# Mixing waits by bank, x in two transfers, plain fp32 attention in halves, and products of ones in two idle places of TensorE

## The chip, the cores and the metric

The kernel runs on the 8 cores of one Trainium2 chip. The cores share nothing while they run: each computes 64 output tokens of the sequence of 512 and repeats the tokens before them that it needs. The metric is device time in microseconds (us), that of the slowest core.

## The reference

It is a decoder of two layers over one sequence of 512 tokens with 1024 features, all in float32. What matters here, cut down:

```python
def sgu_mixer(h, w_in, v_gain, w_s, b_s, w_out):
    z = jax.nn.gelu(h @ w_in, approximate=False)
    u, v = jnp.split(z, 2, axis=-1)
    v = rms_norm(v, v_gain).reshape(B, nc, CHUNK, SGU_GROUPS, SGU_GROUP_DIM)
    s = jnp.einsum('gts,bcsgd->bctgd', jnp.tril(w_s), v) + b_s.T[:, :, None]
    return (u * s.reshape(B, S, SGU_WIDTH)) @ w_out

def reference(...):
    for i in range(2):
        hn = rms_norm(h, mix_norm[i])
        h = h + (sgu_mixer(hn, ...) if i == 0 else swa_mixer(hn, ...))
        h = h + conv_glu_ffn(rms_norm(h, ffn_norm[i]), ...)
```

`swa_mixer` is attention of 16 query heads on 4 key heads over a window of 128 tokens, with normalised queries and keys, a bias by distance and a sink in the softmax. `conv_glu_ffn` projects up to 2 x 2816 features, convolves three tokens, gates and projects down.

## The kernel before, in words

The kernel is one program with an instruction list written by hand for each engine; semaphores set the order between them. All weights come as one **stream** of 200 chunks of 128 x 1024 float32 (512 KB each), loaded by SP's queue (`load`, line 399) into ten raw slots. A raw slot is free again when its chunk has been split, or, for a chunk in `WHOLE`, when TensorE has used it. SP waits in order for that, so a slot that is late holds back every load behind it.

A **split** chunk is turned by ScalarE into a high half (line 574) and by VectorE into the rest (line 825), both in the fast fp32r format, in a ring of five. `advance(to)` on both engines splits ahead of use. TensorE then makes three products for each (high by high, high by low, low by high). A **whole** chunk (`whole_chunk`, line 1295) skips both splits and the ring and is multiplied as plain fp32 straight from its raw slot. Before the change only every fourth chunk of the second up-projection is whole.

The stages, in TensorE's order:
- **Opening and V.** x comes in eight transfers (line 404). ScalarE and VectorE scale and split each tile (lines 582, 835). `value_tile` makes 16 tiles of the gate's v half, one per chunk, 24 products each. Squares of x are summed on GpSimd and VectorE; `sums(0)` and `spread(0)` stand after tiles 0 and 1 and give the norm's row, which VectorE needs to evict a tile (line 910). `turn_values` transposes finished tiles.
- **U and mixing.** 16 tiles of the u half; after tile 4 the spatial products (`spatial`, line 1358) begin, each into one of the banks 4, 5, 6 in turn. Banks 5 and 6 still hold turned values until VectorE has copied them (line 903, `place_values`). Ahead of `spatial(0)` TensorE waits for all twelve copies:

```python
                if g == 4:
                    pe.wait_ge(v_placed, 12)
```

- **Output projection, first FFN.** Not touched.
- **Keys and values, queries, attention, output.** Four chunks of keys and values, 4 + 4 chunks of queries (`C_Q`), 8 of the output projection (`C_WO`). The 16 heads go in two batches of 8, c = 0 and 1. For each batch: the queries are turned (`turn_q`), `scores(c)` fills four banks, VectorE adds the bias (1087), takes the maximum of all eight heads (1095), ScalarE exponentiates (750), VectorE divides (1113), TensorE turns the weights (1484) and multiplies the values (`weigh_values`). Queries, keys, turned weights, values and the result are all split in two halves and multiplied three times. Transposing the weights of batch 0 waits for the bias of batch 1 (`s_biased` 16).
- **Second FFN.** 44 chunks up (eleven rounds f of four chunks, line 1295 for the whole one) and 22 down, for 69 tokens.

## Time and profile before

| | |
|---|---|
| Time, median of 3 runs | 496.28 us (495.82 to 496.95) |
| The profiled execution, its own time | 495.29 us |
| Its span on the slowest core | 493.6 us (the eight cores: 491.0 to 493.6) |
| TensorE busy | 460.7 us, 93% |
| VectorE, ScalarE, GpSimd busy | 393.4, 319.8, 204.7 us |
| HBM read | 110.92 MB, 228 GB/s over the span |

In the profile PE is TensorE's products and PEld its weight loads, DVE is VectorE, ACT ScalarE, POOL GpSimd, SP the engine whose queue issues most transfers. A row of a timeline gives the start, the duration, engine, line and tiles; in brackets the idle time before it and what ended that. A product's duration contains its pipeline, so neighbouring products overlap: the time that one costs is the distance of the starts. PEclk is the share of full clock that TensorE was granted: 1.00 is 2.4 GHz and 0.50 is 1.2 GHz, and a stretch between has both in it. An fp32 product without a split shows as two instructions.

### The profile page before, as it was taken

Reading aid. Unit: us, or ns where it says so; the run is one execution under the profiler, and the core shown is the slowest. Engines: PE = TensorE matmul, PEld = TensorE weight load, DVE = VectorE, ACT = ScalarE, POOL = GpSimd, SP = SyncE. Lnnn points to the kernel's source line nnn. Section 1 sums busy time; section 2 is a strip of 40 time slices with the busy share of each in tenths; the row PEclk is TensorE's granted clock in tenths of the full one; section 3 lists DMA queues with packets and bytes.
Section 4 is the critical chain, followed back from the end, with each engine's and each line's share of the span. In section 5 each row is a group of like instructions: output and inputs, shape, how many; then the busy total and the mean of one; then the engine's idle time right before and its main releaser. Section 6 shows DMA issues by size and latency. Waiting matters only on the chain. (4 is left out here: it accounts for less than half of the span.)

```text
span 493.6 us, 7871 instructions; the slowest of 8 cores (491.0 to 493.6 us)
## 1 busy us (share of the span) xinstructions
PE 460.7 (93%) x2796; PEld 391.7 (79%) x2796; DVE 393.4 (80%) x639; ACT 319.8 (65%) x555; POOL 204.7 (41%) x215
## 2 busy tenths in 40 slices
PE   3899998999999999999999999999469899999995
PEld 3799998999999999999999999975256455544552
DVE  4766677678477899999999966778886888888993
ACT  5465576676344888787876654547555777777870
POOL 6544400455132126464646431233100147777770
PEclk9899998999999999999999999999858999999999
DMA  7999897354697987777666777785025799999980
GB/s 196 302 322 317 181 300 229 125 168 128 197 313 226 259 264 226 237 207 219 209 199 227 208 242 228 219 256 189 4 88 163 228 296 341 332 331 317 336 297 23
DMA packets 35467, 112.89 MB, mean 229 GB/s; under 512 B 3609, under 2 KB 9161, under 8 KB 35427
## 3 DMA queue, kind: packets, MB, share of 16 engines
q1 hardware_dynamic: 33072, 110.30, 71.5%
q10 hardware_dynamic: 2227, 2.03, 2.3%
q8 instruction: 22, 0.36, 0.3%
q14 instruction: 18, 0.15, 0.1%
q0 software_dynamic: 128, 0.05, 0.1%
HBM read 110.92 MB, written 1.45 MB: 228 GB/s over the span
## 5 line engine op out<-in xcount | busy, mean ns | idle before, releaser
L825 DVE TENSOR_TENSOR w_l<-raw_a,w_h 128x1024 fp32r<-128x1024 f32 x129 | 159.4, 1252 | 32.0 <-ACT w_h L574 31.7
L1230 PE MATMUL ps<-hn_s,w_h 128*128 128x392 f32 x480 | 144.2, 369 | 0.3
L574 ACT ACTIVATE w_h<-raw_a 128x1024 fp32r<-128x1024 f32 x129 | 132.8, 1048 | 15.3 <-DMA raw_a<-stream 10.3
L1231 PE MATMUL ps<-hn_s,w_l 128*128 128x196 f32 x480 | 121.8, 254 | 0.0
L1231 PEld LDWEIGHTS ps<-hn_s,w_l 128*128 128x128 f32 x480 | 92.6, 193 | 0.0
L1230 PEld LDWEIGHTS ps<-hn_s,w_h 128*128 128x128 f32 x480 | 91.1, 190 | 1.7 <-issue 1.3
L1230 PE MATMUL ps<-act_s,w_h 128*128 128x392 f32 x304 | 89.2, 365 | 1.1 <-DVE w_l L825 0.6
L825 DVE TENSOR_TENSOR w_l<-raw_b,w_h 128x1024 fp32r<-128x1024 f32 x60 | 73.0, 1242 | 13.3 <-ACT w_h L574 13.3
L1231 PE MATMUL ps<-act_s,w_l 128*128 128x196 f32 x304 | 76.7, 252 | 0.0
L574 ACT ACTIVATE w_h<-raw_b 128x1024 fp32r<-128x1024 f32 x60 | 60.9, 1046 | 3.4 <-PE ps L1302 3.3
L510 POOL TENSOR_TENSOR ff_p<-ff_c 128x196 f32<-128x196 f32 x22 | 36.3, 1652 | 56.9 <-ACT ff_c L670 56.9
L1230 PEld LDWEIGHTS ps<-act_s,w_h 128*128 128x128 f32 x304 | 57.1, 188 | 2.1 <-DVE w_l L825 1.1
L1231 PEld LDWEIGHTS ps<-act_s,w_l 128*128 128x128 f32 x304 | 58.1, 191 | 0.0
L1316 PE MATMUL ps<-hn_s,w_h 128*128 128x260 f32 x128 | 40.6, 317 | 8.0 <-DVE hn_s L835 7.8
L1300 PE MATMUL ps<-w_h,hn_s 128*69 128x512 f32 (+2 forms) x98 | 43.4, 442 | 0.0
L1301 PE MATMUL ps<-w_l,hn_s 128*69 128x512 f32 (+2 forms) x98 | 38.6, 394 | 0.0
L1302 PE MATMUL ps<-w_h,hn_s 128*69 128x512 f32 (+2 forms) x98 | 38.5, 393 | 0.0
L1317 PE MATMUL ps<-hn_s,w_h 128*128 128x260 f32 x128 | 38.0, 297 | 0.0
L1318 PE MATMUL ps<-hn_s,w_l 128*128 128x260 f32 x128 | 37.9, 296 | 0.0
L582 ACT ACTIVATE hn_s<-h,colp 128x196 fp32r<-128x196 f32 (+1 forms) x24 | 11.2, 476 | 40.9 <-DVE h L868 38.3
L683 ACT ACTIVATE ff_c<-ff_a,colp 128x196 f32<-128x196 f32 x44 | 21.8, 544 | 17.4 <-DVE ff_a L993 17.4
L1316 PEld LDWEIGHTS ps<-hn_s,w_h 128*128 128x128 f32 x128 | 25.6, 200 | 8.9 <-DVE w_l L825 7.8
(182 smaller groups left out, 797.7 us busy)
## 6 DMA issues: line engine op xcount, KB each, us to landing
raw_a<-stream SPq DMA_DIRECT2D x136, 512.0 KB, 6.1
raw_b<-stream SPq DMA_DIRECT2D x64, 512.0 KB, 5.9
mix_w<-ws_t SPq DMA_DIRECT2D x4, 528.0 KB, 8.2
mix_b<-b_s SPq DMA_DIRECT2D x4, 392.0 KB, 8.6
rel_lines<-line_sb ACTq DMA_DIRECT2D x1, 1138.5 KB, 14.3
h<-x_t SPq DMA_DIRECT2D x8, 130.0 KB, 6.1
bias<-rel_lines ACTq DMA_DIRECT2D x1, 845.2 KB
out<-h SPq DMA_DIRECT2D x2, 138.0 KB
```

The lines of the kernel that those rows point to most:

```text
L510: pool.tensor_tensor(ff_p[:, pp % 2, :], ff_c[:, pp % 4, 0, :], ff_c[:, pp % 4, 1, :], ALU.mult)\
L574: act.activation(halves(c)[0], raw(c), ACT.Copy).then_inc(hi_split, 1)
L683: act.activation(ff_c[:, pp % 4, z, :], ff_a[:, pp % 2, z, 2:], ACT.Identity, bias=gain(pc + 3), scale=gain(pc + 2)).then_inc(conv_0, 1)
L825: dve.tensor_tensor(halves(c)[1], raw(c), halves(c)[0].bitcast(F32), ALU.subtract)\
L1230: pe.matmul(both, stat_h, mov, start=start, stop=False)
L1231: return pe.matmul(both[:, 0], stat_l, mov_h, start=False, stop=stop)
L1300: pe.matmul(dst, stat_h, mov_h, start=start, stop=False)
L1301: pe.matmul(dst, stat_h, mov_l, start=False, stop=False)
L1302: return pe.matmul(dst, stat_l, mov_h, start=False, stop=stop)
L1316: pe.matmul(dst, w_hi, hn_h[:, k, :], start=k == 0, stop=False)
L1317: pe.matmul(dst, w_hi, hn_l[:, k, :], start=False, stop=False)
L1318: m = pe.matmul(dst, w_lo, hn_h[:, k, :], start=False, stop=k == KT - 1)
```

## The change

- **Mixing.** The wait for all copies is gone; `spatial(1)` and `spatial(2)` wait for the copy of their own bank.
- **Opening.** SP sends the first half of x, the 48 columns of norm gains, chunk 0, the second half of x, then the chunks; the rest of the columns, and the rows (now laid out 128-fold in HBM, no broadcast), follow chunk 4. ScalarE and VectorE split chunk 0 between the halves of x. All squares are ScalarE's; GpSimd adds four, VectorE four. GpSimd's three small transfers follow its sums. `sums(0)` and `spread(0)` move into the middle of tiles 2 and 3, tiles 0 to 3 get a bank each, and the first two transposes come after tile 4. 24 products of ones (128 x 128, fp32) stand ahead of the first tile.
- **Attention.** Queries 4 to 7 and output chunks 4 to 7 become whole; `hq` holds x times gain for it. Queries, keys, weights and values are plain fp32, one product instead of three. Eviction of the queries moves from VectorE to ScalarE. Softmax goes in halves of four heads; half 1 of the queries is turned between the weight transposes of batch 0, and the scores of batch 1 stand around `weigh_values(0)`. Eight products of ones into bank 7 stand behind the last query chunk and ahead of the first weight transpose. Where `advance` had looked four chunks ahead, `through(c)` splits exactly up to chunk c.

The diff, cut to its core:

```diff
+V_BANKS = (0, 1, 5, 6) + tuple((g + 1) % 2 for g in range(4, GROUPS))
+WARM = 24
 TURNED_BANKS = ((2, 3, 4), (5, 6, 7))
...
 WHOLE_I = 2
-WHOLE = frozenset(C_UP1 + 4 * f + WHOLE_I for f in range(PAIRS // 2))
+WHOLE = frozenset([C_UP1 + 4 * f + WHOLE_I for f in range(PAIRS // 2)] +
+                  [c + 4 + i for c in (C_Q, C_WO) for i in range(4)])
+WO_BANKS = (2, 6)
...
+            sp.dma_start(h[:, 0:4, :], x_t[0]).then_inc(x_landed[0], 16)
+            sp.dma_start(colp[:, 0:PC_CONV], cols[:, 0:PC_CONV]).then_inc(norms_landed, 16)
             load(0)
-            sp.dma_start(colp[:], cols).then_inc(params_landed, 16)
-            for d in range(KT):
-                sp.dma_start(h[:, d, :], x_t[d]).then_inc(x_landed[d], 16)
-            load(1)
-            sp.dma_start(rowp[:], rows.partition_broadcast(P)).then_inc(rows_landed, 16)
-            for c in range(2, CHUNKS):
+            sp.dma_start(h[:, 4:8, :], x_t[1]).then_inc(x_landed[1], 16)
+            for c in range(1, CHUNKS):
                 load(c)
+                if c == 4:
+                    sp.dma_start(colp[:, PC_CONV:], cols[:, PC_CONV:]).then_inc(params_landed, 16)
+                    sp.dma_start(rowp[:], rows).then_inc(rows_landed, 16)
...
+            def first_stats():
+                for i in range(1, 4):
+                    pool.wait_ge(x_squared, i + 1)
+                    if i > 1:
+                        pool.wait_ge(sq_added, i - 1)
+                    pool.tensor_tensor(sq_sum[:], squares[0] if i == 1 else sq_sum[:], squares[i], ALU.add)\
+                        .then_inc(sq_added, 1)
...
-            advance(1 - AHEAD)
-            act.wait_ge(params_landed, 16)
+            act.wait_ge(norms_landed, 16)
             for d in range(KT):
-                act.wait_ge(x_landed[d], 16)
+                act.wait_ge(x_landed[d // 4], 16)
                 spread_hi(0, d, PC_MIX)
-            for d in range(POOL_TILES, KT):
-                act.activation(sq_last[:, d - POOL_TILES, :], h[:, d, :], ACT.Square).then_inc(x_squared, 1)
-            advance(0)
+                if d == 3:
+                    advance(1 - AHEAD)
+            advance(2 - AHEAD)
+            for d in range(KT):
+                act.activation(squares[d], h[:, d, :], ACT.Square).then_inc(x_squared, 1)
+                if d == 3:
+                    advance(3 - AHEAD)
+            advance(2)
             def square_values(j):
...
+            def queries(j):
...
+                act.wait_ge(chunk_used, C_Q + 4 * j + 4)
+                act.activation(q_s[0:NQ, half], ps[0:NQ, j, :], ACT.Copy, scale=r_col[0:NQ, 2, 2:3]).then_inc(q_evicted, 1)
+                act.activation(q_sq[0:NQ, half], ps[0:NQ, j, :], ACT.Square, scale=r_col[0:NQ, 2, 2:3])\
+                    .then_inc(q_squared, 1)
...
+            through(C_WO + 1)
+            queries(0)
+            through(C_WO + 2)
...
+                act.activation(k_t[part, :, x, :], ps[part, 6, 0:2 * WIN].rearrange("p (c n) -> p c n", c=2), ACT.Copy,
+                               scale=qk_gain[part, :]).then_inc(k_placed, 1)
+            turned_q(0)
+            through(C_WO + 3)
+            def exponents(c, half):
+                act.wait_ge(sink_off, 2 * c + half + 1)
+                four = slice(8 * c + 4 * half, 8 * c + 4 * half + 4)
+                for i in range(4 * half, 4 * half + 4):
...
+                    if i % 4 == 0:
+                        act.activation(soft[0:NQ, 4, four], soft[0:NQ, 2, four], ACT.Exp).then_inc(sink_exp, 1)
+            def turned_p(c):
+                act.wait_ge(p_turned, 2 * c + 2)
...
+                    act.activation(pt[:, c, x, 0, :], ps[:, S_BANKS[c][2 * x], 0:4 * NQ], ACT.Copy).then_inc(pt_first, 1)
+            exponents(0, 0)
+            exponents(0, 1)
+            queries(1)
+            turned_q(1)
+            turned_p(0)
+            through(C_UP1 + 0)
+            act.wait_ge(o_full, 1)
+            act.activation(o_h[:].rearrange("p k n -> p (k n)"), ps[:, S_BANKS[0][0], 0:4 * NQ], ACT.Copy)\
+                .then_inc(o_hi, 1)
+            exponents(1, 0)
+            exponents(1, 1)
+            through(C_UP1 + 1)
+            turned_p(1)
+            through(C_UP1 + 3)
...
+            dve.wait_ge(norms_landed, 16)
...
+                dve.wait_ge(x_landed[d // 4], 16)
...
+                if d == 3:
+                    advance(1 - AHEAD)
+            advance(3 - AHEAD)
+            for i in range(1, 4):
+                dve.wait_ge(x_squared, 4 + i + 1)
+                if i > 1:
...
+                so_far = squares[4]
+                dve.tensor_tensor(so_far, so_far, squares[4 + i], ALU.add).then_inc(sq_joined, 1)
+            dve.wait_ge(sq_added, FIRST_ADDS)
+            dve.wait_ge(sq_joined, 3)
+            dve.tensor_tensor(sq_sum[:], sq_sum[:], squares[4], ALU.add).then_inc(sq_joined, 1)
+            advance(4 - AHEAD)
...
+            advance(1)
...
+                if g == 5:
+                    small_tables()
...
+            dve.tensor_tensor(hq[:], h[:, :, own], colp[:, PC_MIX + KT:PC_MIX + 2 * KT].unsqueeze(2)
+                              .broadcast_to([P, KT, NQ]), ALU.mult).then_inc(q_gained, 1)
+            advance(C_Q + 2 - AHEAD)
...
+            def largest(c, half):
+                n = 2 * c + half + 1
+                four = slice(8 * c + 4 * half, 8 * c + 4 * half + 4)
+                dve.wait_ge(s_biased, 4 * n)
+                dve.tensor_reduce(soft[0:NQ, 0, four], s[0:NQ, c, 4 * half:4 * half + 4], AX_X, ALU.max).then_inc(s_max, 1)
+                dve.wait_ge(s_max, n)
...
+            def scale_p(c, half):
+                four = slice(8 * c + 4 * half, 8 * c + 4 * half + 4)
+                dve.wait_ge(p_exp, 8 * c + 4 * half + 4)
+                dve.wait_ge(sink_exp, 2 * c + half + 1)
...
+            def turned_p(c):
+                dve.wait_ge(p_turned, 2 * c + 2)
+                for x in range(2):
+                    dve.tensor_copy(pt[0:LAST_KEYS, c, x, 1, :], ps[0:LAST_KEYS, S_BANKS[c][2 * x + 1], 0:4 * NQ])\
+                        .then_inc(pt_last, 1)
...
+            shift_scores(0, 0)
+            largest(0, 0)
+            shift_scores(0, 1)
+            largest(0, 1)
+            scale_p(0, 0)
+            scale_p(0, 1)
...
+            turned_p(0)
+            through(C_WO + 3)
+            shift_scores(1, 0)
+            largest(1, 0)
+            dve.wait_ge(o_hi, 1)
+            dve.tensor_tensor(o_l[:].rearrange("p k n -> p (k n)"), ps[:, S_BANKS[0][0], 0:4 * NQ],
+                              o_h[:].rearrange("p k n -> p (k n)").bitcast(F32), ALU.subtract).then_inc(o_lo, 1)
+            shift_scores(1, 1)
+            largest(1, 1)
+            through(C_UP1 + 0)
+            scale_p(1, 0)
+            scale_p(1, 1)
+            turned_p(1)
+            through(C_UP1 + 1)
...
+            dve.tensor_copy(o_t[:].rearrange("p k n -> p (k n)"), ps[:, S_BANKS[1][0], 0:4 * NQ]).then_inc(o_placed, 1)
+            through(C_UP1 + 3)
...
+            pe.wait_ge(consts_ready, 1)
+            for i in range(WARM):
+                pe.matmul(ps[:, 4, 0:P], ones[:], ones[:], start=True, stop=True)
...
+                value_tile(g, range(KT // 2))
+                if g == 2:
+                    sums(0)
+                if g == 3:
+                    spread(0, 3)
+                value_tile(g, range(KT // 2, KT))
+                if g == 5:
...
+                    pe.wait_ge(row_ready, 1)
+                    pe.matmul(ps[0:HEADS, SUMS, 0:LINE], rel_sb[:], onehot_sb[:], start=True, stop=True)\
...
+                if g == 4:
+                    turn_values(0)
+                    turn_values(1)
+                if g >= 4:
...
                     pe.wait_ge(mix_added, g - 2)
+                elif g >= 1:
+                    pe.wait_ge(v_placed, 9 + g)
...
-                if g == 4:
-                    pe.wait_ge(v_placed, 12)
                 for i in MIX_TURNS[g]:
...
+                keys = k_t[:, c].rearrange("p x n -> p (x n)")
+                for i in some:
+                    scores_at = ps[0:NQ, S_BANKS[c][i], 0:2 * WIN]
+                    pe.matmul(scores_at, ones_r[0:1, :], beyond[0:1, :], start=True, stop=False)
+                    pe.matmul(scores_at, qt[:, c, i * NQ:(i + 1) * NQ], keys, start=False, stop=True).then_inc(s_full, 1)
...
+                    if j == 0:
+                        token_chunk(C_Q + i, 2 * i, 2, [0], hn_h, hn_l, own, i == 0, i == 3)
+                    else:
+                        if i == 0:
+                            pe.wait_ge(q_gained, 1)
+                        whole_chunk(C_Q + 4 + i, hq, 2 * i, 1, i == 0, i == 3)
...
+                    if j == 1 and i == 1:
+                        scores(0, range(4))
+            def turn_p(c, half):
+                pe.wait_ge(s_biased, 8 * c + 8)
+                pe.wait_ge(p_ready, 2 * c + half + 1)
+                for i in (2 * half, 2 * half + 1):
+                    for x in range(2):
+                        for t, size in tiles:
+                            m = pe.transpose(ps[0:size, S_BANKS[c][2 * x + t], i * NQ:(i + 1) * NQ],
...
+                pe.wait_ge(pt_first, 2 * c + 2)
+                pe.wait_ge(pt_last, 2 * c + 2)
+                pe.wait_ge(v_placed_z, 2)
...
+                    m = pe.matmul(ps[:, S_BANKS[c][0], 0:4 * NQ], v_z[0:size, t, c].rearrange("p z d -> p (z d)")[:, part],
+                                  pt[0:size, c, x, t, :], start=n == 0, stop=n == 3)
...
+            for i in range(8):
+                pe.matmul(ps[:, 7, 0:P], ones[:], ones[:], start=True, stop=True)
+            turn_p(0, 0)
+            turn_q(1)
+            turn_p(0, 1)
+            scores(1, range(2))
...
+            scores(1, range(2, 4))
+            pe.wait_ge(o_lo, 1)
+            for i in range(4):
+                token_chunk(C_WO + i, 2 * (i % 2), 2, [WO_BANKS[i // 2]], o_h, o_l, slice(0, NQ), i % 2 == 0, False)
+                if i == 2:
+                    turn_p(1, 0)
+                    turn_p(1, 1)
+            weigh_values(1)
+            pe.wait_ge(o_placed, 1)
+            for i in range(4):
+                whole_chunk(C_WO + 4 + i, o_t, 2 * (i % 2), WO_BANKS[i // 2], False, i % 2 == 1)
+                if i == 2:
+                    turn_h1(0)
...
+                    if f == 0 and i == 0:
+                        turn_h1(1)
```

## Rows read from the trace of the kernel before

**Rows 1.** Longest waits of TensorE, whole span: total us, times, longest

```profile
PE ps L1316 <- DVE hn_s L835: 7.8, 1, 7.8
PE ps L1484 <- DVE s L1113: 7.5, 2, 7.3
PE ps L1358 <- DVE v_all L903: 1.7, 1, 1.7
PE ps L1300 <- DVE pt_l L1120: 1.3, 1, 1.3
...
PE ps L1453 <- issue: 1.2, 1, 1.2
PE ps L1415 <- DVE q_s L1016: 1.2, 1, 1.2
```

**Rows 2.** Busy us by engine in stretches: PE, PEld, DVE, ACT, POOL; clock, DMA share, GB/s

```profile
18.00:22.00 4.00, 4.00 (x22) 3.90 (x20) 3.19 (x4) 3.22 (x4) 4.00 (x5) 0.57 1.00 321
83.00:87.00 4.00, 4.00 (x18) 3.99 (x19) 1.23 (x2) 0.17 (x1) 0.60 (x1) 0.57 0.75 207
349.00:374.00 25.00, 16.20 (x72) 12.01 (x71) 19.04 (x34) 11.36 (x44) 1.64 (x1) 0.59 0.25 80
```

**Rows 3.** DMA issues of the first 30 us: count, KB each, median us to landing

```profile
h<-x_t SPq DMA_DIRECT2D x8, 130.0 KB, 6.1
...
colp<-cols SPq DMA_DIRECT2D x1, 201.0 KB, 3.7
rowp<-rows SPq DMA_DIRECT2D x1, 106.0 KB, 9.5
```

**Rows 4.** Timeline of the opening: start us, us, engine, line, operation

```profile
7.84 0.56 PE L1316 MATMUL ps<-hn_s,w_h 128*128 128x260 f32 x1 [7.84 <-DVE hn_s L835]
...
9.31 1.40 ACT L582 ACTIVATE hn_s<-h,colp 128x260 fp32r<-128x260 f32 x3 [0.44 <-DMA h<-x_t]
...
11.92 1.02 ACT L592 ACTIVATE mix_w<-h 128x260 f32<-128x260 f32 x3
...
13.62 1.06 ACT L574 ACTIVATE w_h<-raw_a 128x1024 fp32r<-128x1024 f32 x1 [0.68 <-DMA raw_a<-stream]
...
18.48 1.23 DVE L825 TENSOR_TENSOR w_l<-raw_a,w_h 128x1024 fp32r<-128x1024 f32 x1 [0.68 <-ACT w_h L574]
...
32.64 0.43 DVE L910 TENSOR_TENSOR sg_v<-ps,r_row 128x260 f32<-128x260 f32 x1 [1.40 <-PE ps L1318]
...
35.84 0.43 DVE L910 TENSOR_TENSOR sg_v<-ps,r_row 128x260 f32<-128x260 f32 x1 [1.64 <-PE ps L1318]
```

**Rows 5.** Timeline around the first mixing product

```profile
81.41 0.68 DVE L903 COPY v_all<-ps 128x512 f32<-128x512 f32 x1
...
82.15 0.94 PE L1358 MATMUL ps<-mix_w,v_all 128*128 128x196 f32 x6 [1.67 <-DVE v_all L903]
```

**Rows 6.** Timeline of the attention stage and the up-projection behind it

```profile
335.67 0.40 PE L1300 MATMUL ps<-w_h,hn_s 128*69 128x512 f32 x1
...
337.07 0.51 PE L1468 MATMUL ps<-ident,kv 128*128 128x128 f32 x4
...
392.26 0.39 PE L1302 MATMUL ps<-w_h,hn_s 128*69 128x512 f32 x1
...
395.52 1.88 PE L1295 MATMUL ps<-raw_a,h_t 128*69 128x512 f32 x4
...
397.48 0.39 PE L1301 MATMUL ps<-w_l,hn_s 128*69 128x512 f32 x1
...
354.23 0.44 ACT L750 ACTIVATE s<-s,soft 69x196 f32<-69x196 f32 x1
...
355.81 1.78 DVE L1095 TENSOR_REDUCE soft<-s 69x8 f32<-69x1568 f32 x1
...
358.34 1.79 DVE L1113 TENSOR_TENSOR s<-s,soft 69x1568 f32<-69x1568 f32 x1
```

**Rows 7.** One 6 us stretch of the last up-projection, same columns

```profile
442.00:448.00 6.00, 5.94 (x26) 3.00 (x25) 4.91 (x11) 4.01 (x7) 4.37 (x5) 1.00 1.01 294
```

More of the change, by code:

```diff
@@ L86 @@
 PAIR_BANKS = (2, 4, 0)
[L88 removed]
+V_BANKS = (0, 1, 5, 6) + tuple((g + 1) % 2 for g in range(4, GROUPS))
+WARM = 24
 TURNED_BANKS = ((2, 3, 4), (5, 6, 7))
[L91 removed]
+FIRST_ADDS = 3
 PC_MIX, PC_FFN, PC_VG = 0, 2 * KT, 4 * KT
@@ L222, in build @@
         ones_r = sb("ones_r", [1, NQ], F32R)
-        sq_last = mix_w[:, 0:KT - POOL_TILES, 0:XW]
+        squares = [sq[:, 0, :], sq[:, 1, :]] + [mix_w[:, i, 0:XW] for i in range(6)]
         act_h, act_l = act_s[:, :, 0, :], act_s[:, :, 1, :]
@@ L251, in build @@
         rel_landed = sem("rel_landed")
-        x_landed = [sem(f"x_landed{d}") for d in range(KT)]
+        x_landed = [sem(f"x_landed{d}") for d in range(2)]
         raw_landed = [sem(f"raw_landed{i}") for i in range(RAW_A + RAW_B)]
@@ L1289, in token_chunk, with whole_chunk @@
                 m.then_inc(chunk_used, 1)
-            def whole_chunk(c, k0, bank, first, last):
+            def whole_chunk(c, stat, k0, bank, first, last):
                 pe.wait_ge(raw_landed[plan[c][0]], 16 * plan[c][1])
                 for kk in range(2):
-                    m = pe.matmul(ps[0:NQ, bank, :], h1_t[:, k0 + kk, :], raw(c)[:, kk * 512:(kk + 1) * 512],
+                    m = pe.matmul(ps[0:NQ, bank, :], stat[:, k0 + kk, :], raw(c)[:, kk * 512:(kk + 1) * 512],
                                   start=first and kk == 0, stop=last and kk == 1)
@@ L1302, in mm3_moved, with value_tile @@
                 return pe.matmul(dst, stat_l, mov_h, start=False, stop=stop)
-            def value_tile(g):
+            def value_tile(g, ks):
                 c = C_V + g
-                pe.wait_ge(lo_split, c + 1)
-                if g >= 3:
-                    pe.wait_ge(v_scaled, g - 1 if g >= 5 else g - 2)
-                for k in range(KT):
+                if ks.start == 0:
+                    pe.wait_ge(lo_split, c + 1)
+                    if g >= 4:
+                        pe.wait_ge(v_scaled, 2 if g < 6 else g - 1)
+                for k in ks:
                     if g == 0:
```

329 lines of the change are left out of this document (88 added, 241 removed).

## The prediction

> **What bounds the kernel now.** I began with the page's busy shares and slices: TensorE is busy 93% of the span, and no other engine over 80%. So I went on to what TensorE waits for. The list of its waits [rows 1] has three places and little else: 7.8 us ahead of its first product, 1.7 us for the copy of turned values at the first mixing product, and 11.2 us in attention (7.5 + 1.3 + 1.2 + 1.2). Third, the stretches behind those places [rows 2]: the mean granted clock is 0.57 to 0.59 of full, so TensorE runs partly at 1.2 GHz after it has idled. The reader is to see that each wait is paid twice, once as idle time and once in slow products. Everywhere else TensorE works without a gap at 1.00, so a stage that gets shorter shifts what follows unless the stream of weights cannot follow.
>
> The change edits just these three places. I sum against the profiled execution's own time, 495.29 us, which stands 0.99 us under the median of the runs, 496.28.
>
> **Opening.** What must be replaced is the time from the start to the end of value tile 5; its eviction starts at 35.84 [rows 4], as soon as the tile is done. With the change:
> - First half of x and the gains. They are issued at 0.8 and 1.3 us. The old table of columns took 3.7 us to land, the tiles of x 6.1, the broadcast rows 9.5 [rows 3]. The gains have as many rows as the old columns and come from the same table, so I take 3.7: landed at 5.0. Bounds are 3.7 and 9.5.
> - ScalarE: four scalings at 0.47 (three in 1.40), chunk 0 at 1.06, four scalings, chunk 1 [rows 4]: 6.9, 8.0, 9.8, 10.9. VectorE splits chunk 0 in 1.23: 9.2. TensorE therefore starts at 9.2, later than the 7.84 of before. VectorE's other four tiles of x, 0.48 each by its share of that loop, end at 11.1, chunk 1 at 12.4.
> - ScalarE's squares take 0.34 each (three in 1.02), so chunk 2 is scaled at 13.3 and split at 14.5; the last sum of squares is there at 16.2.
> - TensorE: a tile with its transposes takes 35.84 - 32.64 = 3.20 us [rows 4], 2.87 of it for 24 products and the rest for transposes. Tile 0 ends at 11.5, tile 1 runs from 12.4 to 15.3, tile 2 with the sums to 18.9, tile 3 with the spread to 22.2, tiles 4 and 5 with three transposes and the line product to about 29.6.
>
> That is 6.2 us less than 35.84. It assumes that chunks land at over 300 GB/s in the first 12 us. Chunk 1 landed just before 13.62 in the old order [rows 4], behind eight transfers of x; two transfers with rows four times as long should clear it by 9.8, but I cannot see that, so I take **-5.6 us**. Bounds: -0.5 (gains at 9.5) and -7.
>
> The 24 products of ones: a whole chunk, two products of 512 columns, takes 397.48 - 395.52 less one step of 0.23, so 1.73 us [rows 6]; 128 columns are a quarter of one product, 0.216 us at 2.4 GHz and 0.43 at 1.2. 24 of them take 5.2 to 10.4 us from 1.1 us on and end between 6.3 and 11.5. Cover is the wait for x until 9.2; the cost is 0 to 2.3 us, and I take 0, since part of them will run at the upper clock. The moved small transfers of GpSimd (needed only at tile 5) and the late table of columns hide behind tiles 2 to 5; uncovered, the rows would cost what they cost now, some microseconds at tile 6.
>
> **Mixing.** TensorE idles 1.67 us for the last copy, which ends at 82.1 [rows 5], then runs 4 us at a mean clock of 0.57 [rows 2], which is 1.7 us of lost work. With waits by bank `spatial(0)` needs bank 4 only, long free, and bank 5 was copied two tiles earlier. Behind the removed wait stands VectorE's next duty, `mix`, needed two tiles later. **-3.3 us**; bounds 0 (the wait only moves to `mix`) and -3.4.
>
> **Attention.** From the end of query half 0, where the next chunk starts at 335.67 (the key transposes follow it at 337.07, so a split chunk takes 1.40), to the end of the first round of the up-projection (392.26 + 0.23) are 56.8 us [rows 6]. TensorE's work there becomes:
> - 8 whole chunks of 1.73: 13.8. (Split they were 1.40: each loses 0.33 on TensorE, and gains the splits on ScalarE and VectorE.)
> - scores, 8 banks: 392 of 512 columns of 0.865 is 0.66, and 0.18 for the row of ones: 6.7
> - values, 8 products of 276 columns, 0.47 each: 3.7
> - 4 split chunks, 1.40 each: 5.6; first up-projection round, 3 x 1.40 + 1.73: 5.9
> - all transposes, by their spacing at full clock: 3.6; eight products of ones, 0.216 each: 1.7
>
> Sum 41.0 us. The waits are next. VectorE's maximum of 1.78 and its scaling of 1.79 [rows 6] halve, and a batch no longer waits for the other's bias. Walking the chain: ScalarE exponentiates four heads in 2.0 us (0.44 each and the sinks), the first half's weights are scaled at about 347.9, the second's at 350.0; the ones end at 348.6, so they cost 0.7 and cover most of that wait. Weights of batch 1 come at 360.9 and 362.2, and TensorE is there at 360.1: two waits of 0.85. With 0.5 for the copy of the result, 0.7 at the ones, and 0.9 in the first round for the maximum of splits and gains I count 3.5 us. The bound from above is that all the present 11.2 us stay, from below 2. I take 5.3, nearer to the count, with half as much again for what a chain drawn misses. 56.8 - 41.0 - 5.3 = **-10.5 us**; bounds -4.6 and -13.8. VectorE's new product for `hq`, 552 columns, lies in a place where it waits for ScalarE; uncovered it is 0.7. The eviction that moves to ScalarE stands there behind two chunk splits and ahead of the key copy, which waits for the key transposes anyway.
>
> **Sum.** -5.6 - 3.3 - 10.5 = -19.4: 475.9 for the profiled execution, and by the median's 0.99 more **476.8 us**.
>
> **The stream.** Eight more whole chunks hold raw slots until TensorE uses them, and SP queues behind each. The second FFN takes four chunks, 2.1 MB, a round of some 6.2 us (3 x 1.40, 1.73 and a transposition): 340 GB/s. A weak stretch there moved 294 GB/s with DMA share 1.01 [rows 7], and TensorE was busy 5.94 of 6. So the stream follows with little to spare, and only the ten slots filled during attention cushion it; I put no cost on it, bounds 0 and 5.
>
> **Rivals.**
> - *The clock falls again.* Two waits of 0.85 with 0.5 us of work between are near to what preceded the present fall, two waits of 1.2 [rows 1, 2]. For it speaks that likeness, against it that busy stretches of 10 us lie on both sides. Price: 4 us at 0.57, 1.7 us, once or twice, in attention or opening: 478.5 to 480.5. Chance 0.15.
> - *The gains are late.* Their rows are 192 bytes long, and the slowest landing among the old small transfers was 9.5 [rows 3]. ScalarE's first scaling would start at 10.8 instead of 5.0, and the opening gains next to nothing: 482. Against it, the columns' 3.7. Chance 0.08. The Trainium skill, "DMA: Bandwidth & Descriptors", section "Specifications", asks for at least 512 bytes for line rate, because shorter writes are read, modified and written; the gains lie below that. By that rule this transfer is slow, and the sum would be this rival's; the trace shows no row of this length on SP's queue.
> - *The mixing wait only moves,* to `mix_added`: the last copy shows VectorE 1.7 us behind TensorE [rows 5]. Then 3.3 us are lost again: 480. Against it, `spatial(3)` comes two tiles later. Chance 0.04.
> - *The stream cannot follow:* 1 to 5 us given back in the second FFN, 478 to 482. Chance 0.06.
> - *Slower than before:* the clock stays at 1.2 GHz through attention, because waits recur in every half. At the lower clock 41.0 us of work take 82, so the time would be 476.8 + 41, 518. Each us of work at the lower clock costs one, so it decides from 19.4 of the 41 us on, where the whole gain is gone. Against it: at present, with 11.2 us of waits, the mean clock of 349 to 374 is still 0.59 [rows 2]. Chance 0.03.
>
> **How the numbers follow.** The forecast has 0.64, with its own bounds 472.5 to 479; the rivals above have 0.15, 0.08, 0.04, 0.06 and 0.03. The range reaches to the clock, the gains, mixing and the stream: 472.5 to 482.5. A measurement of this kernel can tell about 0.2%, 1 us, from no change. Every case but the last is faster by far more: faster 0.96; same 0.01 for a half-way version of the last; slower 0.03.
>
> **What would show it.** Right: a first product of values at about 9.2 with starts 0.12 apart and tile 5 done before 31; no idle time ahead of the first spatial product, and clock 1.00 in the 4 us behind; from query half 0 to the first round of up-projection 46 us, with waits under 1 us each. Wrong: ScalarE's first scaling after 6; any stretch of 4 us under clock 0.9 in attention; a wait of TensorE for a split in the second FFN.

## The result, and the profile after

The changed kernel takes **484.48 us** (median of 4 runs, 483.62 to 484.96) beside 496.37 for the kernel before on the same chip: a ratio of 0.9758 (95% interval 0.9738 to 0.9778). That is 12 us less where 19.4 were forecast, and 2 us above the range. The profiled execution took 483.62 us, its span 481.6 on core 3, the slowest (479.3 to 481.6 over the cores). All kernels below but the first four ran on chips that held part of the cores under full clock for long stretches, the kernel before included, so of these no times are compared, only stretches of cores whose granted clock the windows show.

The forecast's terms can be read off one by one: the stage borders lie on TensorE's timeline, in core 0 of before and core 3 of after, each the slowest.

| stage, by its end on TensorE | before | after | gained | forecast |
|---|---|---|---|---|
| opening: first U product | 68.32 | 67.14 | 1.2 | 5.6 |
| mixing: first whole query chunk | 335.67 | 330.97 | 3.5 more | 3.3 |
| attention: end of the first up-projection round | 392.49 | 380.07 | 7.7 more | 10.5 |
| the rest: end of the span | 493.6 | 481.6 | -0.4 | 0 |

The list of TensorE's waits after, to be set against [rows 1]:

```profile
PE ps L1312 <- DVE w_l L845: 2.4, 1, 2.4
PE ps L1490 <- DVE s L1116: 1.7, 3, 0.9
PE ps L1334 <- POOL ones L462: 1.1, 1, 1.1
PE ps L1241 <- DVE diag L872: 0.8, 1, 0.8
PE ps L1295 <- DVE w_l L845: 0.7, 1, 0.7
PE ps L1290 <- DVE h_t L1165: 0.7, 1, 0.7
...
PE ps L1290 <- DVE o_t L1148: 0.5, 1, 0.5
PE ps L1295 <- DVE o_l L1138: 0.3, 1, 0.3
```

The copy of turned values is gone from it, and attention's waits have shrunk to parts of a microsecond. What is new are 2.4 us for the split of chunk 0 behind the products of ones. The 0.8 for the diagonal, from which the spread is made, had a smaller forerunner of 0.5 in the kernel before. The 0.7 at line 1295 falls into the last down-projection (453.28 us) and stands in the kernel before as well.

**Mixing.** Core 3 has no wait ahead of its first spatial product, and its windows (busy us by engine, then the granted clock, the DMA engines' busy share and GB/s) show full clock:

```profile
78.00:86.00 8.00, 8.00 (x60) 8.00 (x58) 7.49 (x14) 6.33 (x14) 0.62 (x1) 1.00 0.72 217
```

**Opening.** ScalarE's timeline (start, duration, and in brackets the idle time ahead and what ended it):

```profile
4.73 1.72 ACT L596 ACTIVATE hn_s<-h,colp 128x260 fp32r<-128x260 f32 x4 [2.42 <-DMA colp<-cols]
8.62 1.06 ACT L588 ACTIVATE w_h<-raw_a 128x1024 fp32r<-128x1024 f32 x1 [2.17 <-DMA raw_a<-stream]
10.09 1.72 ACT L596 ACTIVATE hn_s<-h,colp 128x260 fp32r<-128x260 f32 x4 [0.42 <-DMA h<-x_t]
12.00 1.06 ACT L588 ACTIVATE w_h<-raw_a 128x1024 fp32r<-128x1024 f32 x1 [0.18 <-DMA raw_a<-stream]
12.96 0.71 ACT L608 ACTIVATE sq<-h 128x260 f32<-128x260 f32 x2
```

and TensorE's:

```profile
4.63 3.99 PE L1334 MATMUL ps<-ones 128*128 128x128 f32 x32
10.99 0.39 PE L1312 MATMUL ps<-hn_s,w_h 128*128 128x260 f32 x1 [2.37 <-DVE w_l L845]
24.31 0.71 PE L1241 MATMUL ps<-diag,ones 128*128 128x260 f32 x2 [0.82 <-DVE diag L872]
33.81 0.61 PE L1346 MATMUL ps<-onehot_sb,rel_sb 32*16 32x264 f32 x2
67.14 0.43 PE L1225 MATMUL ps<-hn_s,w_h 128*128 128x392 f32 x1
```

The gains were on time (first scaling at 4.73), but ScalarE then idled 2.17 us for chunk 0, and x half 1 came at 10.09. So the first product of values started at 10.99, not at 9.2. Tile 5 was done at 33.81, where the line product follows it until 34.36; the forecast had 29.6 with the line product in it. The rate at which data landed, by windows of that core:

```profile
4.00:5.00 1.00, 1.00 (x6) 1.00 (x6) 0.00 (x0) 0.27 (x1) 0.00 (x0) 1.00 0.97 224
5.00:6.00 1.00, 1.00 (x10) 1.00 (x9) 0.62 (x2) 1.00 (x4) 0.00 (x0) 1.00 1.16 201
6.00:7.00 1.00, 1.00 (x11) 1.00 (x10) 1.00 (x3) 0.45 (x2) 0.00 (x0) 1.00 0.61 194
7.00:8.00 1.00, 1.00 (x11) 1.00 (x10) 0.07 (x1) 0.00 (x0) 0.00 (x0) 1.00 1.03 261
12.00:15.00 3.00, 3.00 (x16) 3.00 (x15) 1.76 (x3) 3.00 (x6) 1.16 (x1) 0.50 1.01 287
```

That is 194 to 261 GB/s from 4 to 8 us, where the forecast took over 300; from 8 to 12 us the eight cores had 303 to 321. The last line shows the second price: behind the 2.37 us of idle time the granted clock stood at 0.50.

On core 0, which kept its clock, TensorE then waits twice more on the way to tile 5, for the sum of the squares and for the diagonal:

```profile
19.20 0.83 PE L1235 MATMUL ps<-ones,sq_sum 128*128 128x1 f32 x6 [0.51 <-DVE sq_sum L906]
23.94 0.71 PE L1241 MATMUL ps<-diag,ones 128*128 128x260 f32 x2 [0.92 <-DVE diag L872]
```

**Attention.** TensorE's timeline, against [rows 6]:

```profile
335.09 0.39 PE L1461 MATMUL ps<-beyond,ones_r 1*69 1x392 f32 x1
335.41 0.88 PE L1462 MATMUL ps<-k_t,qt 128*69 128x392 f32 x2
336.21 0.39 PE L1461 MATMUL ps<-beyond,ones_r 1*69 1x392 f32 x1
...
339.50 1.88 PE L1290 MATMUL ps<-raw_b,hq 128*69 128x512 f32 x4
342.93 1.95 PE L1515 MATMUL ps<-ones 128*128 128x128 f32 x16
344.72 0.65 PE L1490 MATMUL ps<-ident,s 69*128 69x69 f32 x8
358.44 0.68 PE L1490 MATMUL ps<-ident,s 69*128 69x69 f32 x8 [0.85 <-DVE s L1116]
359.73 0.80 PE L1490 MATMUL ps<-ident,s 69*128 69x69 f32 x8 [0.61 <-DVE s L1116]
376.88 1.94 PE L1290 MATMUL ps<-raw_a,h_t 128*69 128x512 f32 x4 [0.71 <-DVE h_t L1165]
```

A bank of scores takes 1.12 us from start to start, not 0.84; and behind the waits of 0.85 and 0.61 the clock fell again, to 0.52, as the windows show:

```profile
357.00:360.00 3.00, 1.54 (x15) 0.96 (x14) 2.45 (x7) 1.84 (x6) 0.00 (x0) 1.00 0.00 0
360.00:363.00 3.00, 3.00 (x14) 1.94 (x12) 1.92 (x3) 1.64 (x3) 0.00 (x0) 0.52 0.00 0
363.00:366.00 3.00, 2.46 (x10) 1.67 (x9) 0.71 (x2) 0.00 (x0) 0.18 (x1) 0.91 0.00 0
```

All eight cores have these waits. On core 3 and core 6 the clock fell; there 37.4 us pass from the last two query chunks (339.50 on core 3) to the up-projection's whole chunk (376.88), on the other six 35.8. I call this stretch B. The time is the slowest core's.

**Two measures.** B for attention; and A for the opening, from ScalarE's split of chunk 1 (12.00 above) to the end of tile 5 (33.81). A is 21.66 to 21.69 us on six cores and 21.81 and 21.96 on cores 3 and 6, although the first products started anywhere from 10.31 to 11.04. So something other than the first product sets tile 5, and it comes a constant time behind ScalarE's work on x half 1 and chunk 1.

### The profile page after: what moved, and what is told of

It reads as the page before. It is cut to its first block and busy times, and to the rows that moved or that the text cites. A ratio compares the mean times of both kernels' runs of the same rounds, so it can differ in the third digit from the quotient of the medians.

```text
span 481.6 us, 7911 instructions; the slowest of 8 cores (479.3 to 481.6 us)
## 1 busy us (share of the span) xinstructions
PE 465.4 (97%) x2828; PEld 388.7 (81%) x2828; DVE 382.0 (79%) x633; ACT 312.2 (65%) x551; POOL 202.0 (42%) x207
## 5 line engine op out<-in xcount | busy, mean ns | idle before, releaser
L1225 PE MATMUL ps<-hn_s,w_h 128*128 128x392 f32 x480 | 142.7, 366 | 0.2
L588 ACT ACTIVATE w_h<-raw_a 128x1024 fp32r<-128x1024 f32 x127 | 130.5, 1048 | 9.6 <-DMA raw_a<-stream 3.6
L1225 PEld LDWEIGHTS ps<-hn_s,w_h 128*128 128x128 f32 x480 | 90.1, 188 | 1.7 <-issue 1.4
L845 DVE TENSOR_TENSOR w_l<-raw_b,w_h 128x1024 fp32r<-128x1024 f32 x54 | 65.6, 1241 | 12.3 <-ACT w_h L588 12.3
L588 ACT ACTIVATE w_h<-raw_b 128x1024 fp32r<-128x1024 f32 x54 | 55.2, 1047 | 4.0 <-PE ps L1297 3.7
L1312 PE MATMUL ps<-hn_s,w_h 128*128 128x260 f32 x128 | 38.3, 299 | 2.4 <-DVE w_l L845 2.4
L1295 PE MATMUL ps<-w_h,hn_s 128*69 128x512 f32 (+2 forms) x90 | 40.2, 447 | 0.0
L1313 PE MATMUL ps<-hn_s,w_h 128*128 128x260 f32 x128 | 36.9, 288 | 0.0
L1314 PE MATMUL ps<-hn_s,w_l 128*128 128x260 f32 x128 | 36.8, 288 | 0.0
L1296 PE MATMUL ps<-w_l,hn_s 128*69 128x512 f32 (+2 forms) x90 | 35.4, 394 | 0.0
L1297 PE MATMUL ps<-w_h,hn_s 128*69 128x512 f32 (+2 forms) x90 | 35.4, 393 | 0.0
L563 POOL TENSOR_TENSOR act_s<-fq_c 128x134 fp32r<-128x134 f32 x11 | 22.7, 2060 | 17.1 <-ACT fq_c L827 17.1
```

Source lines behind the costliest of these rows:

```text
L563: pool.tensor_tensor(act_h[:, two, 2:NQ], gates, values, ALU.mult).then_inc(prod_q_hi, 1)
L588: act.activation(halves(c)[0], raw(c), ACT.Copy).then_inc(hi_split, 1)
L845: dve.tensor_tensor(halves(c)[1], raw(c), halves(c)[0].bitcast(F32), ALU.subtract)\
L1225: pe.matmul(both, stat_h, mov, start=start, stop=False)
L1295: pe.matmul(dst, stat_h, mov_h, start=start, stop=False)
L1296: pe.matmul(dst, stat_h, mov_l, start=False, stop=False)
```

## Experiments

All edits are made to the changed kernel.

**Mixing: the wait put back** (`old_mix`).

```diff
+                if g == 4:
+                    pe.wait_ge(v_placed, 12)
                 for i in MIX_TURNS[g]:
```

> The changed kernel with the one wait for all turned values back ahead of the first spatial product. Theory (the mixing step of the prediction holds): TensorE idles about 3 us there again and its granted clock falls below 0.85 in the 4 us behind it, so the end of query half 0 comes 3.0 to 3.8 us later than in the changed kernel's trace (330.97 us) and the time is 487.5 to 488.3 us beside 484.5. Rival (the gain seen there comes from elsewhere, for instance from the earlier opening): less than 1 us, under 485.5 us.

Measured: 486.47 us, ratio 0.9787 (0.9769 to 0.9805), 2.0 us over the changed kernel, between the ranges of theory and rival. The wait is there on each core; on core 4 in the timeline:

```profile
80.67 0.94 PE L1366 MATMUL ps<-mix_w,v_all 128*128 128x196 f32 x6 [1.67 <-DVE v_all L927]
```

What follows it differs. From 82 to 86 us the clock is 0.57 to 0.64 on cores 0, 2, 4 and 5 and stays at 1.00 on the other four; on core 4:

```profile
82.00:86.00 4.00, 4.00 (x20) 4.00 (x19) 0.75 (x3) 0.37 (x2) 0.60 (x1) 0.64 0.74 229
```

From the first U product to the end of query half 0 the changed kernel takes 263.8 to 264.1 us. With the wait it is 265.7 to 265.8 us on the four cores that keep their clock and 267.4 to 267.6 on the four that lose it. So the wait costs 1.9 us and the clock another 1.7, which is the forecast's sum. The time moves by less, 2.0 us: in this execution no core loses its clock both here and in attention (there it is cores 1 and 3).

**Opening: ones up to the first product** (`long_warm`). `WARM = 34`.

> The changed kernel with 34 products of ones at the start where it has 24, so that they last until about 10.8 us and the first product of values follows at 11.0 us with no idle time. Theory (the 2.37 us gap costs the clock): the granted clock, 0.50 from 12 to 15 us in the changed kernel, stays at 1.00; tile 5 is done 1.3 to 1.7 us before 33.81 us and the time is 482.8 to 483.3 us. Rival (the stretch is bound by the landing of the chunks, the slow clock hid behind them): tile 5 at 33.4 to 33.9 us and 484.2 to 484.7 us, with waits for DVE's splits where the slow products were.

Measured: 484.23 us, ratio 0.9741 (0.9722 to 0.9759). The clock stayed at 1.00 on all eight cores, and A is 21.66 to 21.70 on all of them. Whether the clock falls there or not, A stays: the theory falls. The rival's time came true, its reason only in part: on the way TensorE waits 0.5 us for the sum of squares and 0.9 for the diagonal, as above, and 0.2 to 0.8 for splits on the cores read. Of the slow products of the changed kernel at most 0.3 us (A of core 6) reached tile 5.

**Opening: nothing behind chunk 0** (`hold`).

```diff
             load(0)
+            sp.wait_ge(x_landed[0], 16)
             sp.dma_start(h[:, 4:8, :], x_t[1]).then_inc(x_landed[1], 16)
```

> The changed kernel with SP waiting for x half 0 to land before it issues x half 1 and all behind it, so that x half 0, the gains and chunk 0 (1.07 MB) have the DMA engines to themselves. Theory (chunk 0 lands at 8.62 us because the transfers issued behind it share the engines: about 1.6 MB had been moved by then): chunk 0 lands at 5.5 to 6.8 us, DVE's split ends at 8.0 to 9.2, the first product of values starts at 8.1 to 9.3 us and the time is 482.0 to 484.0 us. Rival (a transfer takes so long early in the run whatever is behind it): chunk 0 still lands after 8 us, x half 1 now lands after 11, and the time is 484.5 to 486.5 us.

Measured: 485.31 us, ratio 0.9764 (0.9742 to 0.9786). Chunk 0 was split from 7.18 to 8.38 us on (median 7.96, in the changed kernel 8.36), so the transfers behind it cost it some 0.4 us and no more. On core 1 it was still on its way at 7.63, though from 6 to 7 us the engines were busy only 0.27 of the time (last but one column):

```profile
5.00:6.00 1.00, 1.00 (x8) 1.00 (x7) 0.07 (x1) 0.73 (x2) 0.00 (x0) 1.00 0.94 184
6.00:7.00 1.00, 1.00 (x11) 1.00 (x10) 1.00 (x3) 0.99 (x3) 0.00 (x0) 1.00 0.27 70
```

The first product came 0.4 us sooner in the median, and tile 5 no sooner (33.88 against 33.74), since x half 1 was there no earlier (10.37 against 10.21); A is 21.67 to 21.69 on seven cores and 22.33 on core 5. So early transfers are slow with less queued behind them as well; why, these runs do not show. An earlier first product is worth nothing as long as x half 1 is not earlier too.

**Attention: one kind of product after the other** (`grouped`).

```diff
                 for i in some:
-                    scores_at = ps[0:NQ, S_BANKS[c][i], 0:2 * WIN]
-                    pe.matmul(scores_at, ones_r[0:1, :], beyond[0:1, :], start=True, stop=False)
+                    pe.matmul(ps[0:NQ, S_BANKS[c][i], 0:2 * WIN], ones_r[0:1, :], beyond[0:1, :], start=True, stop=False)
+                for i in some:
+                    scores_at = ps[0:NQ, S_BANKS[c][i], 0:2 * WIN]
                     pe.matmul(scores_at, qt[:, c, i * NQ:(i + 1) * NQ], keys, start=False, stop=True).then_inc(s_full, 1)
```

> The changed kernel with the products for the keys beyond the window of one call of scores issued together (4, 2 and 2), and the plain fp32 key products behind them, instead of bank by bank. Theory (each change between an fp32r product and a plain fp32 one costs about 0.15 us): the four banks of the first scores take 3.5 to 3.8 us where they took 4.45, the eight together 1.2 to 1.7 us less, and the time is 482.8 to 483.6 us. Rival (a plain fp32 key product takes its 0.80 us whatever stands next to it): 4.3 to 4.5 us for the four, 484.2 to 484.8 us.

Measured: 484.54 us, ratio 0.9741 (0.9722 to 0.976): no gain. Core 3 of its timeline:

```profile
334.44 0.93 PE L1460 MATMUL ps<-beyond,ones_r 1*69 1x392 f32 x4
335.29 2.85 PE L1463 MATMUL ps<-k_t,qt 128*69 128x392 f32 x8
337.98 1.88 PE L1290 MATMUL ps<-raw_b,hq 128*69 128x512 f32 x4
...
345.36 0.68 PE L1491 MATMUL ps<-ident,s 69*128 69x69 f32 x8 [0.46 <-DVE s L1116]
```

Four banks take 3.54 us instead of 4.41, with six changes between the two kinds fewer: 0.145 each. That half of the theory holds. The time does not move, because VectorE gets its first bank later (on core 0 it starts 1.9 us behind the first product of the scores instead of 1.3) and TensorE, done sooner, waits: on core 0 0.51 us for ScalarE's eviction of the queries and 0.46 for VectorE's scaling. From the first scores to the up-projection core 6, which kept its clock, takes 40.4 us instead of 40.2. On the other seven the clock falls at the longer waits (0.70 to 0.80 from 345 to 350 us), and it is 40.7 to 42.4. So less work in the scores does not shorten the attention.

**Opening: squares into ScalarE's idle time** (`early_squares`, then `early_both`).

```diff
                 if d == 3:
+                    for e in range(4):
+                        act.activation(squares[e], h[:, e, :], ACT.Square).then_inc(x_squared, 1)
                     advance(1 - AHEAD)
-            advance(2 - AHEAD)
-            for d in range(KT):
+            advance(3 - AHEAD)
+            for d in range(4, KT):
                 act.activation(squares[d], h[:, d, :], ACT.Square).then_inc(x_squared, 1)
-                if d == 3:
-                    advance(3 - AHEAD)
```

> The changed kernel with ScalarE's first four squares of x moved into its idle time ahead of chunk 0's split (1.42 us there on core 0), and the last four behind chunk 2's split. Theory (tile 5 follows the landing of x half 1 by 23.3 to 23.8 us on all cores of the changed kernel and of long_warm, since the squares behind it, their sum, the mean, the root and the spread are one chain that TensorE waits for): the waits for the sum of squares (0.5 us) and for the spread (0.9 us) go, tile 5 is done 1.0 to 1.4 us nearer to that landing (22.1 to 22.7 us behind it), and the time is 482.8 to 483.6 us beside 484.5. Rival (the start of the first product sets tile 5): the distance stays at 23.3 to 23.8 us and the time at 484.2 to 484.8 us.

On cores 0 and 1, at 1.00 for the first 34 us, tile 5 is done 22.4 and 22.7 us behind x half 1's landing, at 32.56 and 32.61; A is 20.8. The wait for the sum of squares is gone on core 0; the one for the diagonal is still 0.8, where the theory had both go. The chain behind x half 1 (four scalings, chunk 1, squares, sum, mean, root, diagonal, spread) is what tile 5 waits for. The next step takes up what the earlier sum offers: the column sums move from the middle of tile 2 to its first quarter.

```diff
+                if g == 2:
+                    value_tile(g, range(2))
+                    sums(0)
+                    value_tile(g, range(2, KT // 2))
+                else:
+                    value_tile(g, range(KT // 2))
-                if g == 2:
-                    sums(0)
```

> early_squares with the column sums of tile 2 moved from its middle to its first quarter (behind two of its eight blocks), since the sum of squares is now there by 17.2 us and TensorE takes it up at 18.6. Theory (the chain behind x half 1 sets the opening): tile 5 follows ScalarE's split of chunk 1 by 20.0 to 20.4 us, where it is 21.67 in the changed kernel and 20.8 with the squares alone; the first U product comes 1.3 to 1.6 us sooner and the time is 482.7 to 483.5 us. Rival (by then the start of the first product sets it): 20.8 us and 483.4 to 484.8.

A is 20.06 to 20.2 on the three cores that kept their clock from 8 to 16 us, as expected, and 20.5 to 21.2 on the five whose mean clock there is 0.79. Both waits are gone, as the rows of core 0 show:

```profile
18.51 0.72 PE L1235 MATMUL ps<-ones,sq_sum 128*128 128x1 f32 x6
23.02 0.71 PE L1241 MATMUL ps<-diag,ones 128*128 128x260 f32 x2
```

With the chain out of the way TensorE sets tile 5, and now the fall that cost at most 0.3 us before costs 0.4 to 1.1.

**Attention: a split out of the softmax** (`late_split`, and once more as `late_split_b`).

```diff
             largest(1, 1)
-            through(C_UP1 + 0)
             scale_p(1, 0)
             scale_p(1, 1)
```

(The split then falls to the call behind `turned_p(1)`.)

> The changed kernel with VectorE's split of the first chunk of the second up projection (1.22 us) moved from ahead of the last two scalings of the softmax to behind the copy of the turned half. Theory (VectorE's softmax is what sets the attention: on core 0 it works almost without a gap from the first scores at 336.1 us to the last scaling at 359.3): the 0.86 us wait of TensorE ahead of turn 1,0 goes, turn 1,1 starts 0.4 to 0.6 us sooner, no core's granted clock falls in the 6 us behind, and since two cores of eight paid 1.5 us there, the time is 482.5 to 483.8 us. Rival (TensorE's own work sets the attention, the waits are filled up elsewhere): 484.2 to 484.8 us.

> The kernel of late_split, timed once more since every kernel of its job, the one before included, ran disturbed. Theory: from the last two query chunks (Q6) to the first whole chunk of the up projection 35.5 us on all cores, where the changed kernel has 35.8 on six cores and 37.4 on two whose clock falls; 482.5 to 483.8 us. Rival: 484.2 to 484.8 us.

In `late_split_b` stretch B ran at 1.00 on all eight cores, and it is 35.5 us on each: no core has the fall. So it is in `best` and `best_c` below, which have the same edit: 24 cores of 24 without the fall. With the attention of the changed kernel, in the seven executions in which B can be read on every core, it is 37.4 us on 24 cores of 56 and 35.8 on the others: two in the changed kernel, two in `old_mix`, five in `long_warm`, four in `hold`, five in `early_both`, four in `after_c` and two in `old_opening_c`. On core 0, from 355 to 380 us, one wait for the scaling is left of the two:

```profile
PE ps L1489 <- DVE s L1116: 1.3, 1, 1.3
PE ps L1289 <- DVE h_t L1164: 0.7, 1, 0.7
PE ps L1289 <- DVE o_t L1147: 0.5, 1, 0.5
```

Moving 1.2 us of VectorE's work, without touching TensorE's, shortens B by 0.3 us, and by 1.9 beside a core that lost its clock. It is one wait of 1.3 us where there were 0.85 and 0.61; why that keeps the clock on every core these runs do not settle. Only 0.3 of the 1.2 us come through because VectorE, free sooner, now waits for ScalarE's exponents ahead of its last scaling:

```profile
357.31 0.16 DVE L1111 TENSOR_TENSOR soft<-soft 69x4 f32<-69x4 f32 x1 [0.75 <-ACT s L766]
```

That the chain of the softmax on VectorE and ScalarE, not TensorE's work, sets the attention is shown by this run and `grouped` together.

**The ones.** `range(8)` to `range(0)` behind the query chunks (`no_ones`, and once more as `no_ones_b`), and `WARM = 0` (`no_warm`):

> The changed kernel without the eight products of ones behind the last query chunk. Theory (they only fill a wait for VectorE's first scaling, 0.7 us, and then run past it by 1.1): turn 0,0 starts 0.9 to 1.2 us sooner, but turn 0,1 still follows the second scaling, so that scores 1 start within 0.3 us of before; the granted clock stays at 1.00 up to there and the time is 484.0 to 484.8 us. Rival (they keep the clock up): the clock falls to 0.5 behind the waits and the time is 485.5 to 487 us.

> The kernel without the eight products of ones behind the last query chunk, timed once more. What the traces of the disturbed job show on the two cores that kept their clock up to there (granted 0.72 and 0.86 from 345 to 357 us; 36.7 and 38.2 us from Q6 to the up projection instead of 35.8): turn 0,0 starts 1.0 us sooner, and the time is 485.5 to 487 us. Rival (the fall is that chip's own): 484.0 to 484.8 us.

On cores 0 to 3 of `no_ones_b`, at 1.00 from 34 to 345 us, the first weight transpose (turn 0,0) starts 1.0 us sooner, and then the clock falls; on core 1:

```profile
344.00:347.00 3.00, 2.03 (x21) 1.44 (x19) 2.50 (x7) 2.27 (x7) 0.42 (x1) 1.00 0.86 285
347.00:350.00 3.00, 3.00 (x7) 1.22 (x6) 1.49 (x3) 1.20 (x2) 2.98 (x1) 0.60 1.02 307
350.00:357.00 7.00, 7.00 (x15) 3.16 (x13) 3.88 (x10) 2.25 (x10) 0.00 (x0) 0.50 0.48 153
```

B is 36.6, 39.5, 39.8 and 39.7 us. The rival holds: the products keep the clock up. Beside the 35.8 us of a core that keeps its clock they are worth 0.8 to 4 us. The same four cores of that chip had 37.4 with the products (`after_c`), and beside that the runs show 2.1 to 2.4 us on three cores and a loss of 0.8 on one.

> The changed kernel without the 24 products of ones at the start. Theory (the chain behind x half 1 sets tile 5, and TensorE has 1.4 us of waits there to give away): the first products of values run 0.22 to 0.24 us apart for 3 to 5 us, which costs 1.5 to 2.5 us of which the waits take 1.4, so tile 5 is 0.2 to 1.1 us further from the landing of x half 1 and the time is 484.6 to 485.6 us. Rival (the ones are what brought the opening's gain): tile 5 2 to 3 us later and 486.5 to 488 us.

On cores 0 and 1 A is 22.1 and 21.7: at most 0.5 us. The first products ran 0.216 us apart, to 12.64 us on core 1, but the chain behind x half 1 hid that. The theory holds in its mechanism, at the lower end of its range.

**Both chains relieved:** the squares, the sums, the moved split, and 28 ones at the start (`best`; once more as `best_c`, on the same chip and together with the changed kernel, which there is `after_c`).

> early_both and late_split together, with 28 products of ones at the start. Both theories: the gains add, 480.8 to 482.4 us, faster than the changed kernel by 2 to 3.6 us. Rival (what is won in the opening is waited for later): 483 to 484.5 us.

> The kernel of best beside the changed kernel in one job. Theory (the two chains set the opening and the attention): 1.5 to 2.5 us faster than after_c. Rival (the second feed-forward, which follows the stream of weights, takes it back): within 0.7 us of after_c.

> The changed kernel itself, the yardstick: 483.5 to 485.5 us.

In `best` A is 20.06 or 20.07 on the seven cores that kept their clock (and 21.1 on the eighth), and B 35.5 on all eight. The first four cores, at 1.00 from 16 us to there, are at the up-projection at 373.1 to 374.8 us, where the changed kernel's eight are at 374.8 to 377.1. Of TensorE's waits of 0.2 us or more from 5 to 68 us, those for the sums and the spread are gone on core 1:

```profile
PE ps L1311 <- DVE w_l L845: 1.7, 2, 1.1
PE ps L1327 <- ACT sg_g L635: 0.2, 1, 0.2
```

In `best_c` the opening is less even. A is 20.05 to 20.07 on five cores and 21.97 on one that lost its clock, but 20.55 and 21.51 on cores 1 and 2, which kept it. On core 2 chunk 2 came late: ScalarE idled 1.90 us for it ahead of the last squares, and TensorE waited 1.0 us for their sum. So the chain is shorter, but still hangs on the landing. Beside `after_c` the first U product comes 0.8 us sooner in the mean of the eight cores (66.1 against 66.9). The first four cores are at the up-projection 2.2 us sooner (374.4 against 376.6 in the mean), and most of that is the fall in attention, which all four of `after_c` have. A gain of some 2 us in the first 375 us is shown twice. Whether it lasts to the end stays open, as the clock was held down from 380 us on.

**The opening alone.** The changed kernel with the opening of before (`old_opening_c`, measured together with `best_c` and `after_c`).

> The changed kernel with the opening of the kernel before, mixing and attention as changed. Theory (over all cores the first U product came at a median of 67.1 us in the changed kernel and 69.0 in the kernel before): 1.2 to 2.5 us slower than after_c. The forecast's term: 5.6 us slower.

The first U product comes at 68.9 to 69.9 us on the first four cores, against 66.0 to 67.2 with the new opening in the same job: 2.6 us between the means. That is a little over what the theory expected of the time, and far from the forecast's 5.6. At the first whole query chunk 2.5 us of it are left and at the up-projection 0.9, because all four cores of `after_c` lose their clock in attention and none of these four does, with the same instructions there. (The same three kernels ran once before, as `best_b`, `after_again` and `old_opening`. Only the first two kept full clock in the opening, on core 1: A is 20.06 us in `best_b` and 21.68 in `after_again`.)

## Why the prediction was wrong

- **Opening, -5.6: this step failed.** The walk rested on the sentence that chunks land at over 300 GB/s in the first 12 us. On core 3 they landed at 194 to 261 from 4 to 8 us. So ScalarE split chunk 0 from 8.62 us on instead of 6.9, scaled x half 1 from 10.09 instead of 8.0 and split chunk 1 from 12.00 instead of 9.8: 2.2 us late.
- **The opening's second gap is the chain behind x half 1.** The walk took the last sum of squares as there at 16.2, 6.4 us behind the start of chunk 1's split; on core 3 it was complete at 19.39, 7.4 behind. And it costed no wait at the sums and the spread, though the trace of the kernel before has both, in rows that are not shown ahead of the prediction:

```profile
16.77 0.83 PE L1240 MATMUL ps<-ones,sq_sum 128*128 128x1 f32 x6 [1.26 <-DVE sq_sum L884]
22.59 0.70 PE L1246 MATMUL ps<-diag,ones 128*128 128x260 f32 x2 [0.49 <-DVE diag L852]
```

- Taking both waits out brought A from 21.67 to 20.06 us: 1.6. TensorE's own work was walked too short as well: the walk's 19.8 contains the line product, so without its 0.55 us some 19.2 (an estimate) stand against 20.06. Its tile 0 should end at 12.1, by its own 9.2 + 2.87, not at 11.5; nothing hangs on that, as tile 1 waits until 12.4. Measured for the whole step: -1.2 between the slowest cores, -2.0 between the medians of all eight (69.01 and 67.05), -2.6 on the four cores of `old_opening_c`.
- **Mixing, -3.3: right,** in the mechanism too: 3.5 in the trace, no wait, and 1.00 from 78 to 86 us, and `old_mix` shows the two parts apart, 1.9 and 1.7 us. The wait only moving to `mix` is refuted. That the second part is paid on every core is not so: with the wait back four of eight kept their clock.
- **Attention, -10.5: the term for the scores and the bound were wrong.** It took 49.1 us on core 3, 47.5 on the cores without a fall, where 46.3 were forecast. The term for the scores was 8 x 0.84 and measured 8 x 1.12, 2.2 us more, as the two kinds of product alternate; the other terms are together some 1.1 us above the forecast. The waits were 3.2 us (1.7, 0.7, 0.5 and 0.3 in the list of waits after) where 5.3 were allowed. That allowance hid part of the miss; its count is also mis-added, as 2 x 0.85 + 0.5 + 0.7 + 0.9 is 3.8 and not 3.5. What the sum missed as a bound is the softmax on VectorE and ScalarE: taking 0.87 us off TensorE's scores brought nothing, taking 1.2 off VectorE's part did.
- **The rival of the clock came true,** at its price and near its place: 1.6 us in attention, on two cores of eight, which are then the slowest. In the opening the clock fell on four cores, but there it cost at most 0.3. It had a chance of 0.15; with 24 of 56 cores over the runs, and the slowest core setting the time, that was far too low.
- **The late gains did not come true.** The gains, 24 KB in rows of 192 bytes, landed 3.4 us after their issue, sooner than the old columns' 3.7. The Trainium skill, "DMA: Bandwidth & Descriptors", section "Specifications", asks for at least 512 bytes for line rate. By that rule the forecast had called this transfer slow; at this size it was not late, and the measurement decides.
- **Stream, 0: right.** The rest took 0.4 us longer, but TensorE's one wait of 0.2 us or more there, 0.7 for a split, stands in the kernel before too, so the stream is not what gave it back. **Not slower:** right; the clock returned to 1.00 after every fall of the changed kernel.
- The missing gain is 4.4 us of the opening and 2.8 of attention; the range left room for one of them, not for both.

## What to carry to other kernels

When several chains end at the same stage, an edit that shortens one is worth only what the next leaves: before pricing an earlier start, walk the chain of statistics, or of softmax, that the later tiles wait for, and look for a distance that stays constant over the cores. Look for its waits in the trace of the kernel before, the small ones too. Do not price the first transfers of a run at the rate of its middle. Where a change leaves short waits behind each other, as here, the slowest of eight cores is likely one that lost its clock; a few idle products or a moved instruction on another engine were cheap against that.

## What the hardware showed unexpectedly

- Early transfers landed slowly in every order tried: 194 to 261 GB/s from 4 to 8 us on core 3 of the changed kernel and 287 from 12 to 15, 153 to 163 from 5 to 8 us on core 0 of the kernel before. Holding back what was queued behind chunk 0 made it only 0.4 us earlier.
- A change between an fp32r and a plain fp32 product cost 0.145 us of TensorE's time (4.41 against 3.54 us for the same eight products, with six changes fewer).
- Under equal waits the clock fell on some cores and not on others of one execution: behind the 1.67 us of `old_mix` on four of eight, behind 0.85 and 0.61 us in attention on two of eight. In the opening of the changed kernel it fell on the four cores that idled 2.2 to 2.7 us and not on the four that idled 1.0 to 1.8.
- The granted clock in the windows read 1.00 from 9 to 12 us on core 1 without the first ones, while the products ran 0.216 us apart, as they do in the changed kernel at 0.50, against 0.12 later: at the start of a run that column does not show the lower level, the spacing does.
